# A hybrid decoder layer: the low parts of the retention weights are subtracted on GpSimd

### What is the reference?

```python
qa, ka, va, qb, kb, vb, gb, gate_a, gate_b = jnp.split(h @ w_in[l], split_idx, axis=-1)
qa = apply_rope(rms_norm(qa.reshape(B, S, DA_HEADS, 2, DA_HALF), q_norm_g[l]), positions, ROPE_DIM, ROPE_THETA)
ka = apply_rope(rms_norm(ka.reshape(B, S, DA_HEADS, 2, DA_HALF), k_norm_g[l]), positions, ROPE_DIM, ROPE_THETA)
...
oa = rms_norm(diff_attention(qa, ka, va, lam), diff_subln_g[l]) * (1.0 - lam_init)
...
ob = retention(qr, kr, vr)
...
x = x + merged @ w_out[l]
x = x + hier_moe(rms_norm(x, norm2_g[l]), ...)
```

### What was edited?

In the steps 3 to 7 of each round GpSimd makes the subtraction that writes a piece of wBL, right behind its power for the norm of q and k. VectorE no longer makes it; its subtractions for wAL stay.

```diff
                     if u0 == "A":
                         pool.wait_ge(S["msA_done"], h8 + (n0 + 1))
                         pool.tensor_tensor(rstd_qk, ms_qk, mhalf[:, 0:4], ALU.pow).then_inc(S["rstdA_done"], 1)
+                        if s % 8 in PREP:
+                            ks = PREP[s % 8]
+                            kk = slice(ks[0], ks[-1] + 1)
+                            pool.wait_ge(S["wB_high"], h8 + kk.stop)
+                            pool.tensor_tensor(wBL[:, kk, :], wB_in[:, kk, :], wBH[:, kk, :].bitcast(F32), ALU.subtract
+                                               ).then_inc(S["wB_low"], len(ks))
...
                     ks = PREP[s % 8]
                     kk = slice(ks[0], ks[-1] + 1)
-                    if tile_at(s)[0] == "A":
-                        low(wBL[:, kk, :], wB_in[:, kk, :], wBH[:, kk, :], S["wB_high"], h8 + kk.stop, S["wB_low"], len(ks))
-                    else:
+                    if tile_at(s)[0] == "B":
                         low(wAL[:, kk, :], wA_in[:, kk, :], wAH[:, kk, :], S["wA_high"], h8 + (8 + kk.stop), S["wA_low"], len(ks))
```

### What does the profiler show before the change?

The page is one execution under the profiler, slowest core; times in us unless marked ns, Lnnn a source line. Parts: engine busy times, 40 slices in busy tenths (PEclk is TensorE's granted clock), DMA queues, the critical chain, the costliest instruction groups (busy, mean ns, idle before and its releaser), DMA issues.

```text
span 1588.0 us, 20422 instructions
## 1 busy us (share of the span) xinstructions
PE 1455.3 (92%) x7059; PEld 1184.4 (75%) x7060; DVE 1130.5 (71%) x1661; ACT 743.7 (47%) x1034; POOL 375.9 (24%) x453
## 2 busy tenths in 40 slices
PE   3999899899899999999999946999999999999980
PEld 3878788787788766666678845788888888888870
DVE  4876785785785656655573255789889998989865
ACT  5542452352353111111121233677888878887860
POOL 5225324424424300000000001233232322232210
PEclk9899999999999999999999967999999999999995
DMA  5210210210210111121142134899999999999968
GB/s 164 57 41 1 57 41 1 57 41 1 57 41 1 41 40 40 42 72 45 53 173 70 67 132 167 334 383 376 382 386 384 384 384 389 382 385 378 384 232 322
DMA packets 106895, 277.53 MB, mean 175 GB/s; under 512 B 15440, under 2 KB 69712, under 8 KB 82256
## 3 DMA queue, kind: packets, MB, share of 16 engines
q1 hardware_dynamic: 96464, 255.72, 44.5%
q0 software_dynamic: 9216, 16.80, 2.9%
q10 hardware_dynamic: 1152, 4.19, 0.6%
HBM read 268.28 MB, written 25.17 MB: 185 GB/s over the span
## 4 chain that ended last, share of the span: by engine, by line
PE 76%; issue 7%; DVE 7%; POOL 3%; DMA 2%; ACT 1%; SPq 0%; POOLq 0%; DVEq 0%; ACTq 0%
PE proj L85 14%; PE proj L87 14%; PE proj L86 14%; PE scores L85 6%; PE scores L87 6%; PE scores L86 6%; PE scores L743 3%; PE scores L526 2%; PE outs L743 2%; PE turned L743 2%; DMA comb<-y_rows 2%; POOL stats L1175 1%; PE outs L786 1%; PE turned L526 1%; PE outs L704 1%
## 5 line engine op out<-in xcount | busy, mean ns | idle before, releaser
L1622 DVE TENSOR_TENSOR w_low<-w_slot,w_high 128x2048 fp32r<-128x2048 f32 x192 | 437.7, 2290 | 71.2 <-ACT w_high L1058 70.4
L1058 ACT ACTIVATE w_high<-w_slot 128x2048 fp32r<-128x2048 f32 x192 | 366.8, 1917 | 120.3 <-DMA w_slot<-in_w_gate 65.1
L85 PE MATMUL proj<-w_high,xeH 128*128 128x512 f32 x512 | 204.1, 399 | 3.3 <-DVE xeL L1643 3.3
L87 PE MATMUL proj<-w_high,xeL 128*128 128x512 f32 x512 | 200.9, 392 | 0.0
L86 PE MATMUL proj<-w_low,xeH 128*128 128x512 f32 x512 | 200.7, 392 | 0.0
L85 PEld LDWEIGHTS proj<-w_high,xeH 128*128 128x128 f32 x512 | 97.4, 190 | 23.1 <-DVE xeL L1643 2.8
L87 PEld LDWEIGHTS proj<-w_high,xeL 128*128 128x128 f32 x512 | 97.0, 189 | 20.9
L86 PEld LDWEIGHTS proj<-w_low,xeH 128*128 128x128 f32 x512 | 97.2, 190 | 19.3
L85 PE MATMUL proj<-wBH,hTH 128*128 128x512 f32 x256 | 108.5, 424 | 0.0
L85 PE MATMUL scores<-w_high,hidH 128*128 128x512 f32 x256 | 102.8, 402 | 3.3 <-DVE hidL L1652 3.3
L1465 DVE RECIPROCAL sig<-sig 128x1024 f32<-128x1024 f32 x16 | 104.9, 6553 | 0.5
(11 more groups left out here) (268 smaller groups left out, 3233.7 us busy)
## 6 DMA issues: line engine op xcount, KB each, us to landing
w_slot<-in_w_gate SPq DMA_DIRECT2D x64, 1024.0 KB, 7.4
w_slot<-in_w_up SPq DMA_DIRECT2D x64, 1024.0 KB, 8.2
w_slot<-in_w_down SPq DMA_DIRECT2D x64, 1024.0 KB, 7.9
wB_in<-in_w_in SPq DMA_DIRECT2D x16, 512.0 KB, 6.0
wC_in<-in_w_in SPq DMA_DIRECT2D x16, 512.0 KB, 5.0
comb<-y_rows SPq DMA_DIRECT2D x16, 512.0 KB, 10.2
wA_in<-in_w_in SPq DMA_DIRECT2D x12, 512.0 KB, 5.9
x_all<-in_x SPq DMA_DIRECT2D x4, 1024.0 KB, 8.0
```

Of the source, the lines that this page charges most:

```text
L85: pe.matmul(out, lh, rh, start=start, stop=False)
L87: return pe.matmul(out, ll, rh, start=False, stop=stop)
L1058: act.activation(w_high[c][:], w_in6[c][:], ACT.Copy).then_inc(S["gu_high" if c < 4 else "d_high"], 1)
L1622: dve.tensor_tensor(w_low[c][:], w_in6[c][:], w_high[c][:].bitcast(F32), ALU.subtract).then_inc(S["gu_low" if c < 4 else "d_low"], 1)
```

### How long did it take before?

| | before |
|---|---|
| time, median of 3 | 1586.29 us |
| the profiled execution: its own time | 1589.92 us |
| its span in the trace | 1588.0 us |
| mean granted TensorE clock | 0.967 |
| TensorE busy (matmul) | 1455.3 us, 92% |
| VectorE busy | 1130.5 us, 71% |
| ScalarE busy | 743.7 us, 47% |
| GpSimd busy | 375.9 us, 24% |
| subtractions that write wBL, on VectorE | 20: 12 of 128x1024 (about 1.22 us), 8 of 128x512 (about 0.68 us) |
| stretch 168 to 226 us (A steps of the second head): TensorE, VectorE, ScalarE, GpSimd busy | 53.93, 48.66, 28.38, 16.46 us of 58.00 |

### Did it help?

New time over old: 1.0078, so slower.

| | before | after |
|---|---|---|
| time, median (4 runs each) | 1586.28 us (1584.24 to 1587.46) | 1598.49 us (1596.96 to 1599.7) |
| ratio to before, 95% interval | | 1.0078 [1.006, 1.0095] |
| span of the profiled execution | 1588.0 us | 1596.7 us |
| VectorE busy | 1130.5 us | 1133.5 us |
| GpSimd busy | 375.9 us | 424.1 us |

The changed kernel is slower by 12 us. On a second chip, beside the kernel before, the same changed kernel measured 1.0054 [1.004, 1.0068], 9 us; the profiled execution of before (1589.92 us by its own time) lay 3.6 us above the median of its kernel, so the two spans stand closer than the medians do. Of GpSimd's 48 us more, its subtractions make 39.0; the rest stands in instructions of the expert stage, behind the heads.

The account below looks back on a forecast made before the run. The prediction took TensorE, stopped by short waits at each step's turn, to bound the heads where the change acts. With 1.6 us gained and nothing new on the path, 1586.3 - 1.6 = 1584.7 us, range 1581.0 to 1588.5.

Parts of the forecast that it names:

- Where the change acts, TensorE is the busy engine and stops in short waits at each step, for qkTL and for the output norm.: A steps of each head: TensorE busy about 54 of 58 us, stopped by short waits for qkTL and the output norm.
- The gain: 0.4 us a head, 1.6 us.: Step 3 of a head: qkTL begins 0.37 us earlier, step 5 0.04 us; counted as 0.4 us a head, 1.6 in four.
- The length of the subtraction on GpSimd: 2.5 us.: GpSimd's subtraction in the A steps: 1024 elements estimated at 2.5 us, from 1.41 us for 576 undisturbed.
- GpSimd stands still while those run, and VectorE doesn't.: During VectorE's subtractions from two SBUF operands, GpSimd is held and VectorE is not; seen as 4.19 us for one GpSimd instruction.
- So nothing new lands on the path.: A steps: GpSimd's subtraction fits its idle time, ending about 190.6 before the power due near 191.2; low parts arrive in time.
- VectorE's rotation going first: Step 3 of the second head: some 0.7 us of VectorE's rotation counted in between, besides the subtraction's 2.5 us.
- The strongest way to the other side: GpSimd held up by, or holding up, VectorE: some 0.3 us in each of 20 steps, 6 us, 1592 us.
- The slower side: Whole kernel: the changed kernel slower by over 0.2%, chance 0.14.

### Why was the prediction wrong?

**The main cause.** GpSimd's subtraction takes 2.39 us, and while it runs, a VectorE instruction that reads two operands in SBUF, or the two-element TENSOR_SCALAR from SBUF to SBUF that writes the negated row maximum, does not get through: it stays busy until GpSimd's instruction ends. The negated maximum went from 5.4 to 24.9 us over 32 instances, TensorE's wait for the rotated q and k behind it from 8.1 to 16.1 us, and the stage behind the heads began 8.5 us later. The changed kernel measured 1.0078 of the kernel before, and 1.0054 on a second chip. With GpSimd's subtraction cut down to one column of a slice and the low parts left out of the matmuls, the order and the waits of the change in place, the kernel measured 0.9984 of the kernel before. With only the negated maximum written in one-element instructions it measured 1.0000; on the same chip the changed kernel with another held form in that place, two elements and two operands in SBUF, measured 1.0046.

The Trainium skill, "SBUF — State Buffer", section "Who interferes with whom", has this as a rule: VectorE and GpSimd share a pair of ports, whoever starts first has it for the whole instruction, and VectorE needs it for a second SBUF input or in a two-port mode, which a TENSOR_SCALAR can enter. The trace agrees: the reduce and the products from PSUM ran on beside GpSimd (0.96 and 0.85 us), the forms with two SBUF operands and the two-element TENSOR_SCALAR waited for its end.

**Where the change acts, TensorE is the busy engine and stops in short waits at each step, for qkTL and for the output norm.** Right of the engine, 54 of 58 us, and right that waits decide. But the list lacked the wait that mattered. In the four heads before the change TensorE waited 11.0 us for the output norm, 8.1 us for the rotated q and k (qkA) and 1.0 us for qkTL; the change left the first alone and doubled the second. In step 3 of the second head qkA was written by 189.47 and TensorE took it at 189.82 without a wait, so some 0.35 us of slack stood against a hold of 1.95 us.

**The gain: 0.4 us a head, 1.6 us.** Right in kind and nearly in size. With VectorE relieved and no long instruction on GpSimd the gain was 2.5 us (0.16%, interval 0.06% to 0.25%, which holds the 1.6), the waits for qkTL were gone and the merge stage began 1.2 us earlier. Taking 20 us off VectorE bought so little because TensorE had waited only 1.0 us for qkTL, the work behind the subtractions.

**The length of the subtraction on GpSimd: 2.5 us.** Right: 2.39 us, and 1.29 us for the small pieces. It fitted into GpSimd's idle time, and GpSimd's next power was not late: 3.15 to 4.25 us of idle time stood before it in the steps of the second head.

**"GpSimd stands still while those run, and VectorE doesn't."** This step failed, and the forecast with it. It rested on one event, in which GpSimd's instruction took 4.19 us in place of 1.41 beside eight VectorE subtractions. There the first of VectorE's eight had begun 0.9 us ahead, and GpSimd's instruction ended 1.3 us after the last was done. The first half of the sentence is true. The second half, that VectorE is never held, does not follow from that event, because it shows one order only. In the A steps the order is the other one: in step 3 of the second head GpSimd's subtraction runs from 188.97 to 191.36, and VectorE's negated maximum begins at 189.27 and ends at 191.39. VectorE was held for 19.5 us in the 20 steps, where the prediction put nothing. The trace of before already had both orders, in two retention steps of the second head, at 251 and at 258 us; first VectorE, then GpSimd:

```profile
251.22 0.29 DVE L1389 TENSOR_TENSOR qkR<-qkCos,qkSin 128x128 f32<-128x128 f32 x1
...
257.77 0.28 DVE L1388 TENSOR_TENSOR qkR<-qkCos,qkSin 128x128 f32<-128x128 f32 x1
257.96 0.57 DVE L1389 TENSOR_TENSOR qkR<-qkCos,qkSin 128x128 f32<-128x128 f32 x1
258.45 0.95 DVE L1276 TENSOR_TENSOR wAL<-wA_in,wAH 128x768 fp32r<-128x768 f32 x1
```

```profile
251.25 0.58 POOL L1180 TENSOR_TENSOR onR<-onR,gn_rows 128x128 f32<-128x128 f32 x1 [0.59 <-DVE onR L1356]
...
257.93 0.46 POOL L1180 TENSOR_TENSOR onR<-onR,gn_rows 128x128 f32<-128x128 f32 x1 [0.52 <-DVE onR L1356]
258.46 1.26 POOL L1182 TENSOR_TENSOR onR<-onR,gn_rows 128x128 f32<-128x128 f32 x1
```

At 251 us VectorE's second product of qkR begins 0.03 us ahead of GpSimd's product and takes 0.29 us, and GpSimd's takes 0.58. At 258 us GpSimd begins 0.03 us ahead, and now VectorE's takes 0.57 us and GpSimd's 0.46. Then VectorE's wAL begins 0.01 us ahead, and GpSimd's next product takes 1.26 us. Each order has its loser.

**"So nothing new lands on the path."** False for that reason. The estimate asked which of GpSimd's own instructions would be late, and even gave 0.7 us to VectorE's rotation going first, but nothing to GpSimd going first, in front of VectorE's list.

**The strongest way to the other side** named the mechanism, GpSimd holding VectorE up, and put it at 0.3 us in each of 20 steps, 1592 us. The holding was 19.5 us in 20 steps, about 1 us each, of which some 8 us reached TensorE. The slower side had a chance of 0.14, and it was the outcome; its price, 6 us, was half of the 12 us measured first, and two thirds of the 9 us on the second chip. The 3 us between those two comparisons stay open.

### What carries over to other kernels?

Before moving elementwise work from VectorE to GpSimd, lay the long GpSimd instruction over VectorE's list at that point and ask which VectorE instruction comes next while it runs, and of what form. In these traces one with two operands in SBUF, or a TENSOR_SCALAR from SBUF to SBUF of two elements or more, waited for its end, however small it was; a reduce or a product that reads PSUM, and a TENSOR_SCALAR of one element, didn't. GpSimd's idle time is then no measure of what the move costs. Look in the trace for instructions of one shape with two lengths, and check both orders, since here a busy time that was too long was the sign of the hold. Where the work must move, put the short held form in another form, or cut the long GpSimd instruction: the first took the whole loss away here, the second nearly half of it. Neither made the move pay: the best of them was level with the kernel before.

### What did the runs show of the hardware?

- A VectorE TENSOR_SCALAR of two elements a partition took up to 2.12 us in place of 0.17 beside GpSimd's subtraction, while the same operation with one element ran beside the same subtraction in 0.15 us. Two one-element instructions in place of one gave 1.0000 of the kernel before, where the changed kernel had 1.0054 on another chip. The Trainium skill, "VectorE: DVE Perf Modes", section "What auto-detection actually checks", has the two-port mode depend on an even or matching size of the outermost dimension longer than one. A one-element operand has no such dimension, and these runs are in line with its staying out of that mode, which no run shows directly.
- A TENSOR_SCALAR of 128x128 from SBUF to SBUF, in the retention steps of the kernel before, took 0.21 us at the shortest and 0.48 at the median of 32; at 251 and at 258 us it ended 0.07 and 0.08 us after GpSimd's instruction beside it.
- The other order stands in the A steps of the kernel before: four times from 184 to 208 us GpSimd's power for the output norm, 0.54 us where it is alone, began 0.16 us behind VectorE's product of the softmax maps (two operands in SBUF) and ended 0.40 us after it, so it took 0.71, 0.85, 0.98 and 1.12 us as that product grew from 0.47 to 0.88 us.
- Between GpSimd instructions issued back to back a waiting VectorE instruction got its turn: with the subtraction cut into instructions of 256 columns the negated maximum took 0.47 us in place of 2.12, the rotation's products behind it met the next pieces (0.65 and 0.73 us), and the kernel took 1593.0 us beside 1597.08 uncut.
- GpSimd's subtraction of 1024 float32 elements a partition took 2.39 us, twice VectorE's 1.22 us.
